# Host-turned x and w_spatial, token-major v and smaller first loads in a hybrid encoder layer

## The diff under test

The host passes x also turned (channels by tokens), w_spatial turned, and all per-channel vectors as one table. TensorE's transposes of x, of v, of w_spatial and of the vectors are gone. x is loaded turned in six pieces, the first of one k-tile each with one k-tile of w_in; x is loaded a second time by rows for the squares. For the chunk of v the product has h stationary and w_in moving, so tokens lie on the partitions; ScalarE reads PSUM, applies 1/rms as its scale and the Gelu in one pass. The four squares of the conv group are summed by VectorE ahead of one matmul.

```diff
+X_PIECES = ((0, 1), (1, 2), (2, 4), (4, 8), (8, 12), (12, 16))
...
-            x_columns(0, 0, 256)
-            raw0_half(slice(0, 2), raw0_landed)
-            x_columns(1, 256, 512)
-            raw0_half(slice(2, 4), raw_landed[0])
-            x_columns(2, 512, 1024)
+            def x_piece_in(j):
+                first, last = X_PIECES[j]
+                sp.dma_start(xT[:, first:last, :], xT_v[:, first:last, :]).then_inc(xT_landed[j], 16)
+
+            def raw0_piece(part, landed):
+                sp.dma_start(raw[0][:, part, :], win_v[:, part, 0:DG]).then_inc(landed, 16)
+
+            def x_early_in(t):
+                sp.dma_start(x_early[t], x_v[:, t, :]).then_inc(early_landed[t], 16)
+
+            x_piece_in(0)
+            raw0_piece(slice(0, 1), raw0_landed[0])
+            x_piece_in(1)
+            raw0_piece(slice(1, 2), raw0_landed[1])
+            x_piece_in(2)
+            raw0_piece(slice(2, 4), raw_landed[0])
+            x_piece_in(3)
             raw_unit(1)
-            x_columns(3, 1024, 1536)
-            x_columns(4, 1536, 2048)
+            x_piece_in(4)
             raw_unit(2)
+            x_piece_in(5)
+            x_early_in(0)
+            x_early_in(1)
+            raw_unit(3)
+            x_early_in(2)
+            sp.wait_ge(x_sq, 1)
+            x_early_in(3)
+            raw_unit(4)
...
             def high_h(k):
-                ae.wait_ge(ht_ps, k + 1)
-                a.activation(h_hi[:, k, :], ps[:, 4 + k % 4, :], ACT.Copy, scale=cols[:, C_MIX + k:C_MIX + k + 1])\
+                ae.wait_ge(xT_landed[x_piece(k)], 16)
+                a.activation(h_hi[:, k, :], xT[:, k, :], ACT.Copy, scale=cols[:, C_MIX + k:C_MIX + k + 1])\
                     .then_inc(ht_hi, 1)
...
+            for k in range(KT):
                 high_h(k)
+            for t in range(NT):
+                square_x(t)
...
-            for h in range(NH):
-                ae.wait_ge(z_stored, NH + h + 1)
-                a.activation(z_v[:, h, :], z_v[:, h, :], ACT.Gelu).then_inc(v_gelu, 1)
-            for h in range(NH):
-                ae.wait_ge(vq_ps, h + 1)
-                a.activation(vq[:, h].rearrange("p n c -> p (n c)"), ps[:, (6, 7, 4, 5)[h], :], ACT.Copy)\
-                    .then_inc(vq_stored, 1)
+            ae.wait_ge(x_rinv, 1)
+            for t in range(NT):
+                if t < NT - 1:
+                    ae.wait_ge(z_ps, 3 + t + 1)
+                else:
+                    ae.wait_ge(w_used, 2 * NU)
+                a.activation(v_rows[:, t, :], ps[:, 4 + t, :], ACT.Gelu, scale=stat[:, 8 + t:9 + t]).then_inc(v_gelu, 1)
...
+                if c == 1:
+                    for h, w in ((h_hi, w_hi), (h_hi, w_lo), (h_lo, w_hi)):
+                        mm = t_.matmul(ps[:, 4 + m, :], h[:, k, cols_m], w[s][:, kk, :],
+                                       start=(k == 0 and w is w_hi and h is h_hi), stop=(k == KT - 1 and h is h_lo))
+                    return mm
...
-            def transpose_x(k):
-
-                pe.wait_ge(x_landed[k // 4 + 1 if k >= 2 else 0], 16)
-                if k >= 4:
-                    pe.wait_ge(ht_lo, k - 3)
-                for t in range(NT):
-                    mm = t_.transpose(ps[:, 4 + k % 4, t * P:(t + 1) * P], x_sb[:, t, k * P:(k + 1) * P], ident)
-                mm.then_inc(ht_ps, 1)
...
-            def transpose_v(h, bank):
-                pe.wait_ge(v_gelu, h + 1)
-                for n in range(NT):
-                    mm = t_.transpose(ps[:, bank, n * P:(n + 1) * P], z_v[:, h, n * P:(n + 1) * P], ident)
-                mm.then_inc(vq_ps, 1)
...
             def mean_square(nth, bank):
                 if nth < CONV:
                     pe.wait_ge(sq_summed, 3 * nth + 3)
-                    t_.matmul(ps[:, bank, :], mean_w, sq[nth][:, 0, :], start=True, stop=True).then_inc(ms_ps, 1)
-                    return
-                for m in range(NH):
-                    pe.wait_ge(sq_ready, NH * nth + m + 1)
-                    mm = t_.matmul(ps[:, bank, :], mean_w, sq[nth][:, m, :], start=(m == 0), stop=(m == NH - 1))
-                mm.then_inc(ms_ps, 1)
+                else:
+                    pe.wait_ge(conv_summed, 3)
+                t_.matmul(ps[:, bank, :], mean_w, sq[nth][:, 0, :], start=True, stop=True).then_inc(ms_ps, 1)
...
-            for h in range(NH):
-                mm = t_.transpose(ps[:, 6, h * P:(h + 1) * P], ws_raw[:, h, :], ident)
-            mm.then_inc(ws_ps, 1)
...
             def low_h(k):
+                ve.wait_ge(xT_landed[x_piece(k)], 16)
                 ve.wait_ge(ht_hi, k + 1)
-                v.scalar_tensor_tensor(h_lo[:, k, :], ps[:, 4 + k % 4, :], cols[:, C_MIX + k:C_MIX + k + 1],
+                v.scalar_tensor_tensor(h_lo[:, k, :], xT[:, k, :], cols[:, C_MIX + k:C_MIX + k + 1],
                                        h_hi[:, k, :].bitcast(F32), ALU.mult, ALU.subtract).then_inc(ht_lo, 1)
...
             split_high(29)
+            for m in (1, 2, 3):
+                ve.wait_ge(sq_ready, NH * CONV + m + 1)
+                v.tensor_tensor(sq[CONV][:, 0, :], sq[CONV][:, 0, :], sq[CONV][:, m, :], ALU.add).then_inc(conv_summed, 1)
+                ve.wait_ge(conv_summed, m)
```

More of the change, by code:

```diff
@@ L93, with x_piece, stored, build @@
 NCOL = C_CONV + 3 * NH
-def build(nc, x, mix_norm, w_in, w_fourier, w_spatial, b_spatial, conv_w, w_pool, pool_scale, out_norm,
-          w_out, ffn_norm, w_group, b_group, w_router, b_router, w_gate, w_up, w_down, final_norm,
-          dft_seq, dft_head, edge_scale, out):
+X_PIECES = ((0, 1), (1, 2), (2, 4), (4, 8), (8, 12), (12, 16))
+def x_piece(k):
+    return [first <= k < last for first, last in X_PIECES].index(True)
+def stored(chunk):
+    return NH * max(chunk - 1, min(chunk, 1))
+def build(nc, x, w_in, w_fourier, b_spatial, w_pool, w_out, ffn_norm, w_group, b_group, w_router, b_router,
+          w_gate, w_up, w_down, final_norm, x_turned, columns, spatial_turned, dft_seq, dft_head, edge_scale, out):
     ctx = ExitStack()
@@ L133, in build @@
         x_sb = at(X, NT, D)
+        xT = at(X, KT, T)
+        x_early = [at(o, D) for o in (ZB, ZC, ZD, ZB)]
         h_hi, h_lo = (h[:, 0:KT * T].rearrange("p (a b) -> p a b", a=KT) for h in (split_h, split_w1))
@@ L140, in build @@
         zT = [at(o, NH, T) for o in (ZC, ZF, ZC, ZD, ZF, ZA)]
-        z_four, z_v, z_u, z_pool, z_gate, z_val = zT
-        rows, rows_mix = at(ZF + 512, P), at(ZF + 640, P)[0:KT]
-        junk = at(ZD, D)
+        z_four, _, z_u, z_pool, z_gate, z_val = zT
         dft = at(ZA, 2, NT, T // 2)
@@ L149, in build @@
         wf = at(ZE, NH, DG)
-        vq = at(ZA, NH, NT, HD)
-        ws_raw = at(ZB, NH, P)
+        v_rows = at(ZF, NT, DG)
         wsT = at(ZB + 512, NH, P)
@@ L155, in build @@
         rstd = [at(ZB, T), at(ZB + 512, T)]
-        sq = [at(o, NH, T) for o in (ZF, ZA, ZC, ZA)]
+        sq = [at(o, NH, T) for o in (ZA, ZF, ZC, ZA)]
         pool_in = at(ZE, POOLW)
@@ L264, in build @@
         x_v = x[0].rearrange("(t p) n -> p t n", p=P)
+        xT_v = x_turned.rearrange("(k p) t -> p k t", p=P)
         out_v = out[0].rearrange("(t p) n -> p t n", p=P)
-        x_landed = [sem(f"x_landed{j}") for j in range(5)]
-        raw0_landed, mix_landed = sem("raw0_landed"), sem("mix_landed")
+        xT_landed = [sem(f"xT_landed{j}") for j in range(len(X_PIECES))]
+        raw0_landed, cols_landed = [sem(f"raw0_landed{j}") for j in range(2)], sem("cols_landed")
+        early_landed = [sem(f"early_landed{t}") for t in range(NT)]
         x_back = [sem(f"x_back{t}") for t in range(NT)]
-        rows_landed, head_landed, edges_landed, gain_landed = (sem("rows_landed"), sem("head_landed"),
-                                                               sem("edges_landed"), sem("gain_landed"))
+        head_landed, edges_landed, gain_landed = sem("head_landed"), sem("edges_landed"), sem("gain_landed")
         dft_landed, wf_landed, mixw_landed = sem("dft_landed"), sem("wf_landed"), sem("mixw_landed")
@@ L283, in build @@
         consts = sem("consts")
-        cols_ps, cols_ready = sem("cols_ps"), sem("cols_ready")
         x_sq, x_rms, x_rinv = sem("x_sq"), sem("x_rms"), sem("x_rinv")
         rstd_ps, rstd_ready = sem("rstd_ps"), sem("rstd_ready")
-        ht_ps, ht_hi, ht_lo = sem("ht_ps"), sem("ht_hi"), sem("ht_lo")
+        ht_hi, ht_lo = sem("ht_hi"), sem("ht_lo")
         w_hi_ready, w0_lo, w_ready, w_used = sem("w_hi_ready"), sem("w0_lo"), sem("w_ready"), sem("w_used")
@@ L291, in build @@
         ab_ps, ab_stored = sem("ab_ps"), sem("ab_stored")
-        vq_ps, vq_stored = sem("vq_ps"), sem("vq_stored")
-        ws_ps, ws_stored = sem("ws_ps"), sem("ws_stored")
         ft_ps, ft_odd, ft_even, ft_stored = sem("ft_ps"), sem("ft_odd"), sem("ft_even"), sem("ft_stored")
@@ L298, in build @@
         yf_ps, yf_stored = sem("yf_ps"), sem("yf_stored")
-        sq_summed = sem("sq_summed")
+        sq_summed, conv_summed = sem("sq_summed"), sem("conv_summed")
```

(153 more changed lines are left out.)

## The computation

```python
h = rmsnorm(x, mix_norm)                  # x is (512, 2048)
z = h @ w_in                              # 7 chunks of 512 channels
u, v = split(gelu(z_sgu), 2)
mixed = einsum("hpq,bnqhc->bnphc", w_s, v.reshape(b, 4, 128, 4, 128)) + b_s.T[None, None, :, :, None]
y = concat([fourier(z_fourier), u * mixed, gate_b * conv(gate_c * val), pool(z_pool)])
y = rmsnorm(y per group, out_norm)
x = x + y @ w_out
h = rmsnorm(x, ffn_norm)
x = x + moe(h)                            # 32 experts, w_gate, w_up, w_down: 604 MB
return rmsnorm(x, final_norm)
```

## The kernel as it stood

| what | before |
|---|---|
| time, median of 3 runs | 2021.51 us (2021.49 to 2022.3) |
| span of the profiled execution | 2020.3 us |
| that execution's own device time | not listed apart; the times of all runs are 2022.3, 2021.49 and 2021.51 us |
| TensorE busy | 1848.6 us (92%) |
| VectorE busy | 594.9 us (29%) |
| ScalarE busy | 182.7 us (9%) |
| GpSimd busy | 249.7 us (12%) |
| HBM read | 679.73 MB, 341 GB/s over the span |
| DMA rate in a slice from about 600 us on | 428 to 431 GB/s |

### Its profile

The page is one execution under the profiler, slowest core; times in us unless marked ns, Lnnn a source line. Parts: engine busy times, 40 slices in busy tenths (PEclk is TensorE's granted clock), DMA queues, the critical chain, the costliest instruction groups (busy, mean ns, idle before and its releaser), DMA issues.

```text
span 2020.3 us, 20896 instructions
## 1 busy us (share of the span) xinstructions
PE 1848.6 (92%) x9414; PEld 1053.7 (52%) x9414; DVE 594.9 (29%) x839; ACT 182.7 (9%) x274; POOL 249.7 (12%) x100
## 2 busy tenths in 40 slices
PE   8999999999969999898988989989889989898896
PEld 7887878788844444344333434434344444433342
DVE  3221656621142223222222223222212312222224
ACT  4000110101110000000000010000001000000003
POOL 4333535434200000000000000000000000000001
PEclk9999999999979999999999999999999999999998
DMA  7222133443389999999999999999999999999995
GB/s 275 83 79 84 63 104 89 164 173 122 112 330 430 428 431 429 428 430 428 430 431 429 430 428 431 428 430 428 431 429 429 429 430 430 429 429 430 429 428 215
DMA packets 68746, 681.12 MB, mean 337 GB/s; under 512 B 10352, under 2 KB 13616, under 8 KB 42416
## 3 DMA queue, kind: packets, MB, share of 16 engines
q1 hardware_dynamic: 65792, 671.16, 79.7%
q0 software_dynamic: 2304, 8.39, 1.0%
q10 hardware_dynamic: 560, 0.21, 0.0%
HBM read 679.73 MB, written 8.39 MB: 341 GB/s over the span
## 4 chain that ended last, share of the span: by engine, by line
PE 54%; DMA 44%; DVE 1%; ACT 1%; issue 0%; SPq 0%; DVEq 0%; ACTq 0%
DMA region_rest<-in_w_gate 25%; PE banks L1203 20%; PE banks L814 15%; PE banks L1008 9%; DMA region_w<-in_w_gate 8%; DMA region_h<-in_w_gate 6%; PE banks L1141 3%; DMA region_rest<-in_w_up 3%; PE banks L1221 2%; DMA region_rest<-in_w_down 1%; PE banks L892 1%; PE banks L904 1%; PE banks L841 1%; DMA region_h<-x_rows,region_rest 1%; PE banks L1126 0%; PE banks L1039 0%
## 5 line engine op out<-in xcount | busy, mean ns | idle before, releaser
L1203 PE MATMUL banks<-region_rest,region_w 128*64 128x384 f32 x2464 | 423.9, 498 | 60.5 <-DMA region_rest<-in_w_gate 47.1
L1203 PEld LDWEIGHTS banks<-region_rest,region_w 128*64 128x64 f32 x2464 | 185.5, 139 | 290.5 <-issue 222.5
L1659 DVE TENSOR_TENSOR region_x<-banks,region_x 128x1024 f32<-128x1024 f32 x120 | 141.3, 1219 | 596.1 <-PE banks L1141 596.1
L814 PE MATMUL banks<-split_h,split_w 128*128 128x512 f32 x864 | 273.6, 394 | 0.5 <-DVE split_w L1311 0.5
L494 POOL TENSOR_TENSOR split_w<-region_rest,split_w 128x2048 fp32r<-128x2048 f32 x42 | 196.9, 4688 | 302.8 <-DVE split_w L1318 302.8
L1221 PE MATMUL banks<-region_rest,region_w 128*64 128x512 f32 x864 | 205.3, 630 | 17.9 <-DVE region_w L1685 12.3
L814 PEld LDWEIGHTS banks<-split_h,split_w 128*128 128x128 f32 x864 | 162.2, 188 | 35.1 <-issue 1.0
L549 POOL DMA_INDIRECT region_h<-x_rows,region_rest x16 | 16.0, 1002 | 1270.8 <-PE banks L1126 1259.7
L814 PE MATMUL banks<-split_w 128*128 128x512 f32 x432 | 168.2, 389 | 0.0
L1203 PE MATMUL banks<-region_w 128*64 128x384 f32 x832 | 144.8, 502 | 20.2 <-DMA region_w<-in_w_gate 17.7
L1008 PE MATMUL banks<-split_w,split_h 128*128 128x512 f32 x512 | 159.2, 392 | 0.0
(11 more groups left out here) (236 smaller groups left out, 1257.2 us busy)
## 6 DMA issues: line engine op xcount, KB each, us to landing
region_rest<-in_w_gate SPq DMA_DIRECT2D x39, 3072.0 KB, 31.3
region_rest<-in_w_up SPq DMA_DIRECT2D x38, 3072.0 KB, 30.9
region_rest<-in_w_down SPq DMA_DIRECT2D x36, 3072.0 KB, 31.1
region_h<-in_w_up SPq DMA_DIRECT2D x13, 3072.0 KB, 29.9
region_w<-in_w_up SPq DMA_DIRECT2D x13, 3072.0 KB, 30.2
region_w<-in_w_down SPq DMA_DIRECT2D x13, 3072.0 KB, 31.1
region_w<-in_w_gate SPq DMA_DIRECT2D x13, 3072.0 KB, 30.9
region_h<-in_w_down SPq DMA_DIRECT2D x13, 3072.0 KB, 31.3
```

The costliest lines, as they stand in the source:

```text
L814: mm = t_.matmul(ps[:, 4 * (c % 2) + m, :], w[s][:, kk, cols_m], h[:, k, :], start=(k == 0 and w is w_hi and h is h_hi), stop=(k == KT - 1 ...
L1203: mm = t_.matmul(ps[h * SLOTS:(h + 1) * SLOTS, u, 0:HF], hTe[:, k, :], ring_gu[slot][:, kk, h * HF:(h + 1) * HF], start=(k == 0), stop=(k ...
L1659: v.tensor_tensor(tile, ps[:, 2 + 2 * c:4 + 2 * c, :], tile, ALU.add).then_inc(comb_added, 1)
```

## Timing with the edit

Run time stayed within half a per cent, down by 0.32%.

The changed kernel took 2014.98 us (median of 6 runs, 2014.56 to 2016.4), the kernel before 2021.62 us in the same comparison (6 runs, 2021.45 to 2023.05): ratio 0.9968, 95% interval 0.9958 to 0.9979. That is 6.6 us less, about half of the 12 us forecast.

What follows compares the result with a forecast made beforehand. TensorE was taken to bound the mixing stage up to 560 us, and the expert weight stream at 430 GB/s from 600 us on. Savings of 12.5 us, less 0.5 us, gave 2009.5 us, range 2005.5 to 2015 us.

Steps and rivals of the forecast that it cites:

- what the change takes back: Mixing stage: second load of x, slower low parts of h and adds of conv squares; 0.5 us taken off in all.
- a late unit 1: Input projection: VectorE's cast and low part about as long as a step's matmuls in unit 0; 0.5 us taken off.
- the second load of x: First 40 us: 4 MB of x loaded again behind the pieces needed first, and should fit; no cost.
- VectorE's adds: Conv mean square: the three adds of conv squares fit under an out-projection unit of 11 us; no cost.
- the slow end: First four units: VectorE paces, 16 low parts 1 us dearer each cost 16 us against 12.5; 2025 us, slower 0.03.
- The first weight tile: Kernel start: half a megabyte instead of one of x and w_in opens the work; an estimated 1.6 us less.
- Transposes of x: Input projection: sixteen groups of four go, 14 after the first matmul at about 0.44 us each; 6.2 us less.
- Transposes of v and of w_spatial: Mixing stage: v's two rows of 0.87 us go, 1.7 us, and those of w_spatial, 0.44 us.
- Conv mean square: Conv group: one of four matmuls, of 3.43 us together, is kept; 2.6 us less.
- Nearly whole to the end: After the mixing stage: time taken off TensorE's path ahead of the expert weight stream should reach the end nearly whole.
- Low parts of h pacing TensorE: Unit 0: low parts reading only SBUF take 1.73 us each instead of 0.75 us from PSUM; 0.5 us taken off.

## Looking back

### Why the prediction was wrong

The main cause of the small gain is a new wait of TensorE ahead of unit 4 of the input projection (units are counted from 0, and unit 4 needs the fifth weight tile). The change moved the four matmuls that spread 1/rms over the tokens from ahead of unit 3 to ahead of the last quarter of unit 3. In VectorE's program the cast of the fifth weight tile stands behind the copy that waits for these matmuls, and it ran only after it, at 50.75 us; GpSimd needs 4.5 us more after the cast. TensorE was idle for 3.76 us, and the next unit took 12.81 us instead of 10.9 us at a lower granted clock: 5.7 us. With the cast put ahead of that copy (and TensorE made to wait for the copy itself), the changed kernel took 2008.9 us instead of 2015.0 us. With the same move made alone in the kernel before, the time rose from 2021.8 us (that kernel in the later comparison) to 2029.0 us.

- The step that failed is the forecast of what the change takes back. It took off 0.5 us, for a late unit 1, and sought the risk only in slower low parts of h, in the second load of x and in VectorE's adds. It had no term for the move of the spreading matmuls and did not follow what VectorE has to do behind their result; that wait cost 5.7 us.
- The measured 2014.98 us lies just inside the stated range, which ended at 2015 us, but by luck: the slow end that the forecast reasoned about was low parts that pace TensorE, and that did not happen.
- The first weight tile, forecast 1.6 us earlier: the first projection matmul started 1.77 us earlier, at 5.49 us instead of 7.26 us.
- Transposes of x, forecast 6.2 us for 14 groups on the path: six of them lie before unit 1, which started 4.2 us earlier (18.63 us against 22.80 us). Of that 1.8 us is the start; the six groups should give 2.6 us and gave 2.4 us, the rest being a wait of 0.24 us ahead of unit 1. Units 1 and 2 then gained 5.1 us (unit 3 began 9.2 us earlier): eight groups, 3.5 us, and the 1.55 us ahead of unit 3 that held the spreading matmuls and a wait for the last low part. The spreading matmuls came back inside unit 3 with 0.91 us. The forecast left out this gain of about 0.6 us.
- Transposes of v and of w_spatial, forecast 2.1 us together: the lead over the kernel before grew from 2.6 us (69.43 against 72.06 us) to 4.9 us (374.94 against 379.81 us), 2.2 us. Right.
- Conv mean square, forecast 2.6 us: 0.86 us instead of 3.43 us, 2.57 us. Right. VectorE's three adds took 6.43 us, 4.98 us of it one add beside a GpSimd subtraction of 4.99 us, but they started at 365.75 us and were done before the first unit of the output projection ended at 374.94 us.
- Nearly whole to the end: right. Before and after, the time from the first gathered rows to the end is 1442.4 us, so 7.4 us of lead at that point is 7.4 us of span.
- Low parts of h pacing TensorE, forecast as a small loss at 1.73 us each: the four of unit 0 took 0.74 to 0.75 us from SBUF, as they had from PSUM. Each began about 0.2 us ahead of GpSimd's subtraction, and GpSimd was the slower one: 1.64 to 1.74 us instead of 1.27 to 1.29 us before. The 1.73 us was a mean of unlike subtractions: of the four in 6.90 us one took 5.09 us beside a GpSimd subtraction, the others 0.7 us each, and four of the same kind nine microseconds earlier took 2.48 us together. Later low parts of h were slower too, two of them 6.81 us together, but VectorE was ahead by then. TensorE lost only the 0.24 us ahead of unit 1, which began with the second weight tile: it landed at about 15.5 us, and its cast and GpSimd's 1.74 us came behind it. The way to a slower end that the forecast priced at 2025 us did not occur.
- The second load of x, forecast to fit: no matmul of the projection waited directly for a load once the first had started, and the second weight tile had been issued at 4.16 us, ahead of the first block of that load at 12.15 us; the fifth tile, loaded behind three of the four row blocks and just after the fourth was issued, lay in SBUF about 10.7 us before its cast.

The rest of the sum held: without the new wait the kernel is 12.9 us faster than before (2008.9 against 2021.8 us in that comparison), where the terms gave 12.5 us less 0.5 us. What was missing is the 5.7 us of the wait, which no term had. In the two profiles the steps add up: 9.2 us of lead at unit 3, less 0.9 us for the spreading matmuls and 5.7 us for the wait, plus 2.2 and 2.6 us, is the 7.4 us by which the span shrank.

### What to carry to other kernels

When a small operation is moved later on the busiest engine, follow its result to the engine that takes it and read what stands behind that reader in its queue: here a 0.7 us copy held back a cast whose data had been there for 10 us, and through it 4.5 us of GpSimd's work. An idle engine in the trace (VectorE, 8.96 us) just ahead of a new step in the chain is the sign to look for. Work that needs nothing from the awaited result goes ahead of the wait, with its own wait for any buffer that the old order had protected by accident.

### What the runs showed of the hardware

TensorE's idle time cost clearly more than itself where it lasted 3.8 to 4.0 us, and little more where it lasted 1.1 us. After 3.76 us of idle the granted clock was 0.56 over the next 3.38 us, and the unit of 48 matmuls took 12.81 us; after 4.0 us of idle, in the kernel before with the move of the spreading matmuls alone, it was 0.62 over 4 us (66 to 70 us), and the unit took 12.60 us. After 1.1 us, in the changed kernel with these matmuls one quarter of a unit earlier, it stayed at 1.00, and the unit took 11.18 us; with no idle it took 10.88 us. The Trainium skill, "TensorE: Matmul & The Clock Gate", section "What's actually happening", says that the clock has two levels, 1.2 and 2.4 GHz, that the lower one is the default and that activity lifts it. The trace agrees: matmuls of 128x512 followed each other every 0.43 us until about 60.3 us and every 0.23 us from 60.8 us on, so the stretch's 0.56 is a mean, and in the next stretch, 60 to 64 us, it was already 0.95.

VectorE and GpSimd hinder each other over SBUF, and one low part can take far more than the forecast's 1.73 us. In the kernel after, with columns start, us, engine, line and operation:

```profile
22.99 6.81 DVE L1256 SCALAR_TENSOR_TENSOR split_w<-region_x,region_rest,split_h 128x512 fp32r<-128x512 f32 x2
...
24.39 4.86 POOL L497 TENSOR_TENSOR split_w<-region_rest,split_w 128x2048 fp32r<-128x2048 f32 x1 [0.18 <-POOL split_w L507]
```

The two low parts of the first line take 0.75 us each alone. Here the first took 1.77 us, beside an earlier GpSimd subtraction that ended at 24.22 us; the second began at 24.69 us, took 5.11 us, and ended at 29.80 us, 0.55 us after the GpSimd subtraction of the second line at 29.25 us. Another low part, one of the three adds of squares, and one subtraction of the kernel before did the same: 0.54 to 0.56 us behind GpSimd's end. Where VectorE began first, as in unit 0, its low part took 0.74 us and GpSimd's subtraction was the longer one. The Trainium skill, "SBUF — State Buffer", section "SBUF: two separate sides", says that VectorE instructions with two SBUF inputs and GpSimd instructions that read SBUF take turns on a shared port pair, each holding it for its whole instruction. These spans agree with it; the profile does not show the port itself.
